# Modulation of three norms in a diffusion backbone: the context half of each chunk on GpSimd, the latent half on ScalarE

## The chip, the cores and the metric

The kernel runs on one core of a Trainium2 chip, as one launch. The metric is the time of one execution in microseconds, measured on the device; the median of three runs of the kernel before is 1165.93 us. A profiled execution is taken besides, and all times inside the kernel come from it.

## The reference, cut to what matters

Two layers work on 256 context tokens and 256 latent tokens of width 1024. Layer 0 mixes with a convolution module, layer 1 with differential attention, and a mixture of 16 experts (two per token) follows each. Ahead of each mixer and of each mixture stands an RMS norm, whose result is modulated per channel, with one shift and scale for the latent tokens and another for the context tokens:

```
def _modulate(h, shift, scale):
    return h * (1 + scale) + shift

h_lat = _modulate(_rms_norm(lat, norm_mix_g[i]), m_lat[0], m_lat[1])
h_ctx = _modulate(_rms_norm(cx, norm_mix_g[i]), m_ctx[0], m_ctx[1])
...
h2_lat = _modulate(_rms_norm(lat, norm_ffn_g[i]), m_lat[3], m_lat[4])
```

The shifts and scales come from a product of SiLU(c) (SiLU(c_ctx) for the context) with `ada_w`. In the last layer only the latent tokens go on to the mixture, so of the four norms with a modulation three work on both kinds of tokens: that ahead of the convolution (`mix0`), that ahead of the first mixture (`ffn0`), and that ahead of attention (`mix1`). The fourth (`ffn1`) and the final norm work on latent tokens alone.

## The kernel before, in words

All arithmetic is float32. Activations lie channel-major in SBUF: X (the residual stream) and H (the input of the next product) are 128 partitions by 8 chunks by 512 tokens; columns 0 to 255 of a chunk are context, 256 to 511 latent. The program of each engine is written out by hand, and semaphores join them; nothing reorders the work at run time, so an engine that waits holds back all that stands behind it in its own program.

A norm over 512 tokens goes through four engines. ScalarE squares X chunk by chunk into V; TensorE sums the squares with a matrix of 1/1024 (L707); ScalarE turns the sum into the factor R with Ln and Exp, a table load (L1122) ahead of each (`take_factor`, L1147 and L1150); VectorE multiplies each of the 8 chunks, H = X times R, 128x512 elements from two SBUF tiles (`norm`, L1383, eight instructions with no wait between them), and counts them in `n_hr`. ScalarE follows: `modulate` (L1158) waits for chunk k and issues two activations on it, context first, then latent, 128x256 elements each, with a per-partition scale from `modA` and a per-partition bias from `mod`; the second counts in `n_h`. The consumer on TensorE waits for `n_h` chunk by chunk: in `mix0` the first product of the convolution (L935, whose first group of 8 chunks takes all 512 columns), in `ffn0` the router (L719, all 512 columns), in `mix1` the first query product (L1006, whose first product takes the 256 latent columns alone). Each float32 matmul shows as two records. In `mix0` the multiplies were done 12 us earlier, and the modulation waits for `modA` (`gain`, L1399), which comes out of the streamed `ada_w` product (L689), a copy, a turn (L700) and an addition (L1393).

What follows each norm: after `mix0`, TensorE makes 8 groups of products, VectorE accumulates filter taps (L1707) into PSUM, and ScalarE and GpSimd share the remaining taps (L1250 makes a product, L580 adds it). After `ffn0`, TensorE turns H into token rows (L671), ScalarE copies the router's result (L1167, behind a table load L1122), VectorE picks experts and places; the list of rows of each expert goes to GpSimd, which gathers them with indirect DMAs (L588). SyncE's queue issues the expert weights in 2 MB pieces (L519): four pieces may go early, and the fifth (`HELD`, L516) waits until the first two gathers have landed. Then 16 experts run on TensorE (L783, L799) as their weights land. After `mix1`, products of queries, keys and values alternate with rotary work and attention.

GpSimd's program is short: it clears UB (L568), issues three loads, adds taps (L580) until 180 us, and then is in `experts(0)` and `experts(1)` with gathers, scatters and waits.

Of the kernel before, what the change touches and what calls it, by code (L numbers as in the profile page):

```python
# [20 lines left out]
ALU = mybir.AluOpType  # L21
ACT = mybir.ActivationFunctionType
# [4 lines left out]
KC = D // P  # L27
SEQ, CTX = 256, 256
NTOK = SEQ + CTX
NT = NTOK // P  # L30
DEPTH = 2
# [172 lines left out]
def build(nc, a, out):  # L204
    with ExitStack() as ctx:
        def sb(name, shape, dt=F32):
            return ctx.enter_context(nc.sbuf_tensor(name, shape, dt))

        def sem(name):
            return ctx.enter_context(nc.semaphore(name))  # L210
# [4 lines left out]
        H = sb("H", [P, KC, NTOK])  # L215
# [12 lines left out]
        mod = [sb(f"mod{l}", [P, MODC, 2]) for l in range(DEPTH)]  # L228
        modA = sb("modA", [P, 2, KC, 2])
# [84 lines left out]
        modA_r, modB_r = sem("modA_r"), sem("modB_r")  # L314
# [18 lines left out]


        n_sq, n_ms, n_hr, n_h = sem("n_sq"), sem("n_ms"), sem("n_hr"), sem("n_h")
        NORM = {k: i for i, k in enumerate(("mix0", "ffn0", "mix1", "ffn1", "fin"))}

        def chunk_done(eng, s, name, k):

            eng.wait_ge(s, NORM[name] * KC + k + 1)  # L340

# [44 lines left out]
        def piece(key):  # L386

            return slot_tile(PLACE[key][0]).rearrange("p (j n) -> p j n", j=KC)

        def landed(eng, key):  # L390
            eng.wait_ge(w_in[PLACE[key][0]], 16 * (PLACE[key][1] + 1))
# [85 lines left out]
        def _(sp):  # L477
# [18 lines left out]
            def experts(l):  # L496
                m = moes[l]

                def load_piece(n):
# [9 lines left out]
                    if n < RING + 3 and slot == NINTH:  # L509
                        if l == 0:  # L510
                            sp.wait_ge(m.hs_w, 16 * TL[0])
                        else:
                            sp.wait_ge(n_ms, NORM["ffn1"] + 1)
                    if n == HELD[l]:
# [37 lines left out]
            for n, (key, _) in enumerate(SEQ_B):  # L552
                if n == 2:
                    load_results(0)
                load(key)
# [11 lines left out]
        def _(pool):  # L567
# [3 lines left out]
            pool.dma_start(rb[:, :], a["router_b"].partition_broadcast(P)).then_inc(rw_in, 16)  # L571
            pool.dma_start(lam[:, :, :].rearrange("p a b -> p (a b)"),
                           a["diff_lambda"].rearrange("l a b -> (l a b)").partition_broadcast(P)).then_inc(lam_in, 16)
            for j in range(KC):
                for i in range(1, MIX_TAPS[j]):
                    n = MIX_ADDS[j] + i - 1
                    pool.wait_ge(tap_m, MIX_OPS[j] + i + 1)
                    if n:
                        pool.wait_ge(tap_s, n)
                    pool.tensor_tensor(Vt[:, j, :], Vt[:, j, :], tap_tmp[:, n % 2, :], ALU.add).then_inc(tap_s, 1)  # L580
# [80 lines left out]
                    pool.nop()  # L661
                pool.wait_ge(m.end, l + 1)

            for l in range(DEPTH):
                experts(l)


        @block.tensor
        def _(pe):
# [3 lines left out]
            def keep_busy(n, bank=0):  # L673

                for _ in range(n):
                    pe.matmul(ps[:, bank, 0:2 * P], ident, C(C_MEAN, 2 * P), start=True, stop=True)  # L676

            def ada_rows(g, first=0, end=KC):

                b = [g >= i for i, _ in BATCHES].count(True) - 1  # L680
                g0, g1 = BATCHES[b]
                key = ada_key(g)
                landed(pe, key)
                if g == g0 and b >= 2 and first == 0:
                    pe.wait_ge(ada_r, b)
                for k in range(first, end):
                    q = k % QUADS
                    at = 2 * (QW // 2 - 1 - (g - g0))
                    mm = pe.matmul(ps[q * QW:(q + 1) * QW, ROWS_BANK[b], :], sc[:, k, at:at + QW], piece(key)[:, k, :],  # L689
                                   start=(g == g0 and k < QUADS), stop=(g == g1 - 1 and k >= QUADS))  # L690
                if end == KC:
                    mm.then_inc(ada_p, 1)
# [17 lines left out]
            def experts(l):  # L710
                m = moes[l]
                T, t0, M, NH = TL[l], T0[l], TM[l], len(moes[l].y_c)
                c0 = t0 * P
                pe.wait_ge(rw_in, 32)
                keep_busy((0, 6)[l])
                for k in range(KC):
                    chunk_done(pe, n_h, f"ffn{l}", k)
                    q, r = k % QUADS, k // QUADS
                    mm = pe.matmul(ps[q * QW:(q + 1) * QW, 3, c0:NTOK], rw[:, k, :], H[:, k, c0:NTOK],  # L719
                                   start=(r == 0), stop=(r == KC // QUADS - 1))  # L720
# [166 lines left out]
                for g in range(KC * T // 2):  # L887
                    st, k = g // KC + t0 // 2, g % KC
# [36 lines left out]
            for j in range(KC):  # L925
                if j >= 2:
                    pe.wait_ge(pw1_g, j - 1)
                for h in (1, 0):
                    key = ("pw1", 0, 2 * h + j // 4)
                    landed(pe, key)  # L930
                    w = piece(key)
                    for k in range(KC):
                        if j == 0 and h:
                            chunk_done(pe, n_h, "mix0", k)
                        mm = pe.matmul(ps[:, 3 + 2 * (j % 2) + h, :], w[:, k, (j % 4) * P:(j % 4 + 1) * P], H[:, k, :],  # L935
                                       start=(k == 0), stop=(k == KC - 1))
                    mm.then_inc(pw1_p, 1)
                if j >= 6:
                    for g in range(2 * j - 8, 2 * j - 6):
                        ada_rows(g)  # L940
# [40 lines left out]
            for g in range(12, 15):  # L981
                ada_rows(g)
            experts(0)


            norm("mix1", Vt, 0, 2)
            def product(i):

                n, r = divmod(i, 12)
                q, g = divmod(r, 4)  # L990
                key = ("qkv", 0, 2 * q + n)
                landed(pe, key)
                bank = (6, 5)[i % 2] if n == 0 else 6
                if i >= 2:
                    pe.wait_ge(prod_c, i - 1 if n == 0 else i)
                if i == 0:
                    keep_busy(9)
                for k in range(KC):
                    if i == 0:
                        chunk_done(pe, n_h, "mix1", k)  # L1000
                    if q == 2:
                        mm = pe.matmul(ps[:, bank, :], H[:, k, g * P:(g + 1) * P], piece(key)[:, k, :],  # L1002
                                       start=(k == 0), stop=(k == KC - 1))
                    else:
                        c0 = 0 if q else CTX
                        mm = pe.matmul(ps[:, bank, c0:NTOK], piece(key)[:, k, g * P:(g + 1) * P], H[:, k, c0:NTOK],  # L1006
                                       start=(k == 0), stop=(k == KC - 1))
                mm.then_inc(prod_p, 1)
# [90 lines left out]
        def _(act):  # L1099
# [36 lines left out]
            def squares(c0, ready):  # L1136
                for k in range(KC):
                    act.wait_ge(*ready(k))
                    act.activation(Vt[:, k, c0:NTOK], X[:, k, c0:NTOK], ACT.Square).then_inc(n_sq, 1)

            def take_factor(name, bank, c0):
# [3 lines left out]
                else:  # L1145
                    act.wait_ge(n_ms, NORM[name] + 1)
                act.activation(R[:, c0:NTOK], ps[:, bank, c0:NTOK], ACT.Ln, bias=epsc[:, 0:1]).then_inc(n_log, 1)  # L1147
# [4 lines left out]
            def modulate(name, l, which, c0):  # L1152

                for k in range(KC):
                    chunk_done(act, n_hr, name, k)
                    for st in range(c0 // CTX, 2):
                        v = H[:, k, st * CTX:(st + 1) * CTX]
                        i = act.activation(v, v, ACT.Identity, bias=mod[l][:, (3 * which) * KC + k, st:st + 1],  # L1158
                                           scale=modA[:, which, k, st:st + 1])
                    i.then_inc(n_h, 1)  # L1160

            def experts(l):
                m = moes[l]
# [111 lines left out]
            for k in range(KC):  # L1275
                act.wait_ge(lnz, k + 1)
                act.activation(H[:, k, :], Vt[:, k, :], ACT.Silu, bias=colB[:, B_LNB + k:B_LNB + k + 1],  # L1277
                               scale=colB[:, B_LNG + k:B_LNG + k + 1]).then_inc(ln_s, 1)
            ada_rows_copy(1)
            act.wait_ge(modA_r, 2)  # L1280
            for j in range(KC):
# [3 lines left out]
                for st in range(2):  # L1285
                    cs = slice(st * CTX, (st + 1) * CTX)
                    i = act.activation(sg[:, j % 2, cs], ps[:, 4 + j % 4, cs], ACT.Identity,
                                       bias=gb2[:, j, st:st + 1], scale=mod[0][:, 2 * KC + j, st:st + 1])
# [67 lines left out]
            squares(CTX, lambda k: (moes[1].mix_x, k + 1))  # L1356
            act.wait_ge(n_ms, NORM["fin"] + 1)
            act.activation(fin_r, ps[:, 2, 0:2], ACT.Ln, bias=epsc[:, 0:1]).then_inc(n_log, 1)
# [9 lines left out]
        def _(v):  # L1368
# [28 lines left out]
            def gain(l, which):  # L1397
                at = (B_FFN if which else B_MIX) + l * KC
                return v.scalar_tensor_tensor(modA[:, which, :, :], mod[l][:, (3 * which + 1) * KC:(3 * which + 2) * KC, :],  # L1399
                                              1.0, colB[:, at:at + KC].unsqueeze(2).to_broadcast([P, KC, 2]), ALU.add, ALU.mult)  # L1400
# [352 lines left out]


            chunk_done(v, n_h, "ffn0", KC - 1)
            gain(1, 0).then_inc(modB_r, 1)
            v.wait_ge(moes[0].mix_x, 2 * KC)
            norm("mix1", 0)
# [101 lines left out]
```

## Time and profile before

| | us |
|---|---|
| three runs | 1162.47, 1165.93, 1167.18 |
| median | 1165.93 |
| the profiled execution's own time | 1167.94 |
| its span in the profile | 1166.3 |

| engine | busy, us | share of the span |
|---|---|---|
| TensorE matmul (PE) | 1042.5 | 89% |
| TensorE weight load (PEld) | 507.2 | 43% |
| VectorE (DVE) | 367.1 | 31% |
| ScalarE (ACT) | 279.5 | 24% |
| GpSimd (POOL) | 195.3 | 17% |

"Busy" counts instructions in execution; PE's ends are modelled, so its 89% is not 89% of its peak. The granted TensorE clock is given as a share of full speed. An engine's name with a q (SPq, POOLq) is its sequencer, which issues DMAs and waits on semaphores. The table says little of the change, since the stages have different limits; the rows further down are read stage by stage.

### The profile page before, as it was taken

To read this page: it belongs to the slowest core of one execution; us is meant where nothing else is said; L and a number is where in the kernel's file an instruction comes from. 1 tells how busy PE (TensorE), PEld (TensorE's weight loads), DVE (VectorE), ACT (ScalarE), POOL (GpSimd) and SP (SyncE) were. 2 spreads that over 40 slices of the span, in tenths; PEclk is the share of its full clock that TensorE was granted. 3 is DMA by queue.
4 is the path that set the end of the run, shared out by engine and by line. 5 is a ranking of instruction groups with operands and counts; after the bars stand their busy time and mean duration, and the time that the engine had idled before them with its cause. 6 is when DMAs were issued, how large, how long until landed. Compare 5 with 4: busy or idle time off the path is not lost.

```text
span 1166.3 us, 12320 instructions
## 1 busy us (share of the span) xinstructions
PE 1042.5 (89%) x4740; PEld 507.2 (43%) x4740; DVE 367.1 (31%) x808; ACT 279.5 (24%) x490; POOL 195.3 (17%) x178
## 2 busy tenths in 40 slices
PE   5699998999999989779779999999898997888778
PEld 3244433443644433233366446444585433333327
DVE  2279996113512111011132104327325211111013
ACT  3346564217010110000024002214522100000003
POOL 2058881000312212111200000000002111111010
PEclk9799999999799999889979999999898999998997
DMA  9952169428699999999583224108438999999932
GB/s 321 385 208 104 41 219 328 173 82 332 249 395 389 390 420 398 384 411 397 197 319 116 72 74 143 40 33 279 154 119 324 401 404 399 404 414 410 420 127 109
DMA packets 64662, 308.62 MB, mean 265 GB/s; under 512 B 6424, under 2 KB 6773, under 8 KB 52306
## 3 DMA queue, kind: packets, MB, share of 16 engines
q1 hardware_dynamic: 56192, 290.47, 64.2%
q0 software_dynamic: 6896, 12.86, 3.3%
q10 hardware_dynamic: 1506, 4.36, 1.0%
q8 instruction: 47, 0.77, 0.3%
q14 instruction: 21, 0.17, 0.0%
HBM read 301.31 MB, written 14.73 MB: 271 GB/s over the span
## 4 chain that ended last, share of the span: by engine, by line
PE 61%; DMA 22%; DVE 9%; ACT 3%; SPq 2%; issue 2%; PEldq 0%; DVEq 0%; POOL 0%; POOLq 0%; ACTq 0%
DMA ring<-in_moe_w_up 16%; PE ps L783 15%; PE ps L799 7%; PE ps L1006 7%; DVE ps L1707 6%; PE ps L671 5%; PE ps L973 5%; PE ps L1002 5%; PE ps L935 4%; DMA H<-in_moe_w_up 3%; PE ps L1071 2%; PE ps L689 2%; SPq L489 2%; DMA ring<-in_ada_w 2%; PE ps L1043 2%
## 5 line engine op out<-in xcount | busy, mean ns | idle before, releaser
L783 PE MATMUL ps<-ring,UB 128*64 128x512 f32 (+1 forms) x1024 | 254.0, 555 | 30.4 <-DMA ring<-in_moe_w_up 18.0
L783 PEld LDWEIGHTS ps<-ring,UB 128*64 128x64 f32 (+1 forms) x1024 | 86.2, 135 | 145.8 <-issue 137.1
L588 POOL DMA_INDIRECT UB<-token_rows,idx x32 | 31.3, 978 | 674.5 <-DVE idx L1505 425.9
L1585 DVE COPY UB<-ps 128x384 f32<-128x384 f32 (+1 forms) x32 | 15.7, 491 | 375.8 <-PE ps L671 375.8
L935 PE MATMUL ps<-H,ring 128*128 128x512 f32 x256 | 112.2, 601 | 1.8 <-ACT H L1158 1.8
L580 POOL TENSOR_TENSOR V<-V,zrow 128x512 f32<-128x512 f32 x77 | 98.0, 1273 | 74.4 <-ACT zrow L1250 64.2
L1190 ACT ACTIVATE sg<-ps 64x512 f32<-64x512 f32 (+1 forms) x46 | 24.1, 525 | 345.4 <-PE ps L783 345.3
L1707 DVE SCALAR_TENSOR_TENSOR ps<-UB,cw,ps 128x512 f32<-128x512 f32 x146 | 99.8, 751 | 1.1
L1006 PE MATMUL ps<-H,ring 128*128 128x256 f32 (+1 forms) x256 | 87.4, 491 | 3.8 <-ACT H L1158 2.8
L799 PE MATMUL ps<-ring,UB 128*64 128x512 f32 (+1 forms) x432 | 82.3, 550 | 2.0 <-issue 2.0
L935 PEld LDWEIGHTS ps<-H,ring 128*128 128x128 f32 x256 | 49.2, 193 | 64.2 <-issue 62.9
L783 PE MATMUL ps<-V,UB 128*64 128x512 f32 (+1 forms) x192 | 65.1, 531 | 5.9 <-DMA W<-in_moe_w_up 5.6
L1006 PEld LDWEIGHTS ps<-H,ring 128*128 128x128 f32 x256 | 47.3, 190 | 39.3 <-issue 30.4
L1250 ACT ACTIVATE zrow<-UB,cw 128x512 f32<-128x512 f32 x77 | 55.1, 720 | 38.7 <-POOL V L580 38.6
L783 PE MATMUL ps<-W,UB 128*64 128x512 f32 (+1 forms) x128 | 52.8, 599 | 12.9 <-DMA ring<-in_moe_w_up 11.4
L616 POOL DMA_INDIRECT expert_rows<-zrow,wrow x32 | 32.1, 1003 | 181.4 <-ACT zrow L1202 138.9
L973 PE MATMUL ps<-H,ring 128*128 128x512 f32 x128 | 55.7, 594 | 1.4 <-ACT H L1277 1.4
L1002 PE MATMUL ps<-ring,H 128*128 128x512 f32 x128 | 56.0, 593 | 0.8 <-ACT W L1312 0.8
L783 PE MATMUL ps<-H,UB 128*64 128x512 f32 (+1 forms) x128 | 48.4, 562 | 8.1 <-DMA ring<-in_moe_w_up 8.1
L1202 ACT COPY zrow<-ps 128x512 f32<-128x512 f32 x32 | 18.8, 587 | 147.9 <-PE ps L799 147.9
L689 PE MATMUL ps<-ring,sc 128*32 128x512 f32 x336 | 45.5, 667 | 8.8 <-DMA ring<-in_ada_w 8.8
L676 PE MATMUL ps<-cst 128*128 128x256 f32 x168 | 42.5, 413 | 10.2 <-POOLq L623 10.2
(231 smaller groups left out, 1169.7 us busy)
## 6 DMA issues: line engine op xcount, KB each, us to landing
ring<-in_moe_w_gate SPq DMA_DIRECT2D x22, 2048.0 KB, 31.4
ring<-in_moe_w_up SPq DMA_DIRECT2D x22, 2048.0 KB, 31.4
ring<-in_ada_w SPq DMA_DIRECT2D x21, 2048.0 KB, 11.7
ring<-in_moe_w_down SPq DMA_DIRECT2D x21, 2048.0 KB, 28.3
ring<-in_conv_pw_w SPq DMA_DIRECT2D x6, 2048.0 KB, 18.9
ring<-in_diff_w_qkv SPq DMA_DIRECT2D x6, 2048.0 KB, 20.0
V<-in_moe_w_up SPq DMA_DIRECT2D x4, 2048.0 KB, 28.6
H<-in_moe_w_down SPq DMA_DIRECT2D x4, 2048.0 KB, 29.3
```

Of the source, the lines that this page charges most:

```text
L580: pool.tensor_tensor(Vt[:, j, :], Vt[:, j, :], tap_tmp[:, n % 2, :], ALU.add).then_inc(tap_s, 1)
L671: return pe.transpose(out, in_, ident[0:n, 0:n])
L676: pe.matmul(ps[:, bank, 0:2 * P], ident, C(C_MEAN, 2 * P), start=True, stop=True)
L689: mm = pe.matmul(ps[q * QW:(q + 1) * QW, ROWS_BANK[b], :], sc[:, k, at:at + QW], piece(key)[:, k, :], start=(g == g0 and k < QUADS), stop= ...
L783: mm = pe.matmul(dst, hT[l][b][:, k * M:(k + 1) * M][:, half_rows(h)], w[:, k, c * n:(c + 1) * n], start=(k == 0), stop=(k == KC - 1))
L799: mm = pe.matmul(down_out(h)[c * n:(c + 1) * n, :], eaT[l][:, k * M:(k + 1) * M][:, half_rows(h)], down[:, k, c * w:(c + 1) * w], start=(k ...
L935: mm = pe.matmul(ps[:, 3 + 2 * (j % 2) + h, :], w[:, k, (j % 4) * P:(j % 4 + 1) * P], H[:, k, :], start=(k == 0), stop=(k == KC - 1))
L973: mm = pe.matmul(ps[:, 4 + j % 4, :], piece(key)[:, k, (j % 4) * P:(j % 4 + 1) * P], H[:, k, :], start=(k == 0), stop=(k == KC - 1))
L1002: mm = pe.matmul(ps[:, bank, :], H[:, k, g * P:(g + 1) * P], piece(key)[:, k, :], start=(k == 0), stop=(k == KC - 1))
L1006: mm = pe.matmul(ps[:, bank, c0:NTOK], piece(key)[:, k, g * P:(g + 1) * P], H[:, k, c0:NTOK], start=(k == 0), stop=(k == KC - 1))
L1250: act.activation(tap_tmp[:, n % 2, :].rearrange("p (s t) -> p s t", s=2), src, ACT.Copy, scale=w).then_inc(tap_m, 1)
L1707: i = v.scalar_tensor_tensor(acc(j), src, w, acc(j), ALU.mult, ALU.add)
```

## The change

In `mix0`, `ffn0` and `mix1` the context half of each chunk goes to GpSimd, as one `tensor_scalar` with two per-partition operands (multiply by `modA`, add `mod`), counted in a new semaphore `n_hp`. ScalarE keeps one activation per chunk, on the latent half. TensorE's consumers wait for both counts, chunk by chunk, and VectorE waits for the last chunk of both before it overwrites `modA` after `ffn0`. GpSimd's three passes stand ahead of the tap additions, of `experts(0)` and of `experts(1)`. `ffn1`, which has no context half, stays as it is but for the loop that it no longer needs.

```diff
--- before.py
+++ after.py
@@ -333,6 +333,7 @@
 
 
         n_sq, n_ms, n_hr, n_h = sem("n_sq"), sem("n_ms"), sem("n_hr"), sem("n_h")
+        n_hp = sem("n_hp")
         NORM = {k: i for i, k in enumerate(("mix0", "ffn0", "mix1", "ffn1", "fin"))}
 
         def chunk_done(eng, s, name, k):
@@ -571,6 +572,16 @@
             pool.dma_start(rb[:, :], a["router_b"].partition_broadcast(P)).then_inc(rw_in, 16)
             pool.dma_start(lam[:, :, :].rearrange("p a b -> p (a b)"),
                            a["diff_lambda"].rearrange("l a b -> (l a b)").partition_broadcast(P)).then_inc(lam_in, 16)
+            def modulate(name, l, which):
+
+                for k in range(KC):
+                    chunk_done(pool, n_hr, name, k)
+                    v = H[:, k, 0:CTX]
+                    pool.tensor_scalar(v, v, modA[:, which, k, 0:1], mod[l][:, (3 * which) * KC + k, 0:1],
+                                       ALU.mult, ALU.add).then_inc(n_hp, 1)
+
+            pool.wait_ge(modA_r, 1)
+            modulate("mix0", 0, 0)
             for j in range(KC):
                 for i in range(1, MIX_TAPS[j]):
                     n = MIX_ADDS[j] + i - 1
@@ -661,8 +672,12 @@
                     pool.nop()
                 pool.wait_ge(m.end, l + 1)
 
-            for l in range(DEPTH):
-                experts(l)
+            pool.wait_ge(modA_r, 2)
+            modulate("ffn0", 0, 1)
+            experts(0)
+            pool.wait_ge(modB_r, 1)
+            modulate("mix1", 1, 0)
+            experts(1)
 
 
         @block.tensor
@@ -715,6 +730,8 @@
                 keep_busy((0, 6)[l])
                 for k in range(KC):
                     chunk_done(pe, n_h, f"ffn{l}", k)
+                    if l == 0:
+                        chunk_done(pe, n_hp, "ffn0", k)
                     q, r = k % QUADS, k // QUADS
                     mm = pe.matmul(ps[q * QW:(q + 1) * QW, 3, c0:NTOK], rw[:, k, :], H[:, k, c0:NTOK],
                                    start=(r == 0), stop=(r == KC // QUADS - 1))
@@ -932,6 +949,7 @@
                     for k in range(KC):
                         if j == 0 and h:
                             chunk_done(pe, n_h, "mix0", k)
+                            chunk_done(pe, n_hp, "mix0", k)
                         mm = pe.matmul(ps[:, 3 + 2 * (j % 2) + h, :], w[:, k, (j % 4) * P:(j % 4 + 1) * P], H[:, k, :],
                                        start=(k == 0), stop=(k == KC - 1))
                     mm.then_inc(pw1_p, 1)
@@ -998,6 +1016,7 @@
                 for k in range(KC):
                     if i == 0:
                         chunk_done(pe, n_h, "mix1", k)
+                        chunk_done(pe, n_hp, "mix1", k)
                     if q == 2:
                         mm = pe.matmul(ps[:, bank, :], H[:, k, g * P:(g + 1) * P], piece(key)[:, k, :],
                                        start=(k == 0), stop=(k == KC - 1))
@@ -1153,11 +1172,9 @@
 
                 for k in range(KC):
                     chunk_done(act, n_hr, name, k)
-                    for st in range(c0 // CTX, 2):
-                        v = H[:, k, st * CTX:(st + 1) * CTX]
-                        i = act.activation(v, v, ACT.Identity, bias=mod[l][:, (3 * which) * KC + k, st:st + 1],
-                                           scale=modA[:, which, k, st:st + 1])
-                    i.then_inc(n_h, 1)
+                    v = H[:, k, CTX:NTOK]
+                    act.activation(v, v, ACT.Identity, bias=mod[l][:, (3 * which) * KC + k, 1:2],
+                                   scale=modA[:, which, k, 1:2]).then_inc(n_h, 1)
 
             def experts(l):
                 m = moes[l]
@@ -1753,6 +1770,7 @@
 
 
             chunk_done(v, n_h, "ffn0", KC - 1)
+            chunk_done(v, n_hp, "ffn0", KC - 1)
             gain(1, 0).then_inc(modB_r, 1)
             v.wait_ge(moes[0].mix_x, 2 * KC)
             norm("mix1", 0)
```

## Rows read from the trace of the kernel before

**Rows 1.** The page, the chain that ended last: shares of the span by engine and line.

```profile
PE 61%; DMA 22%; DVE 9%; ACT 3%; SPq 2%; issue 2%; PEldq 0%; DVEq 0%; POOL 0%; POOLq 0%; ACTq 0%
DMA ring<-in_moe_w_up 16%; PE ps L783 15%; PE ps L799 7%; PE ps L1006 7%; DVE ps L1707 6%; PE ps L671 5%; PE ps L973 5%; PE ps L1002 5%; PE ps L935 4%; DMA H<-in_moe_w_up 3%; PE ps L1071 2%; PE ps L689 2%; SPq L489 2%; DMA ring<-in_ada_w 2%; PE ps L1043 2%
```

**Rows 2.** Windows by stage: length, busy us and count per engine, clock, DMA share, GB/s.

```profile
core 0: us, PE busy (x) PEld busy (x) DVE busy (x) ACT busy (x) POOL busy (x), PEclk, DMA share, GB/s
48.90:66.00 17.10, 15.89 (x33) 7.11 (x34) 0.00 (x0) 9.91 (x18) 0.00 (x0) 0.86 1.05 390
...
309.00:581.00 272.00, 239.71 (x1624) 102.04 (x1624) 51.79 (x119) 24.07 (x46) 46.10 (x48) 0.97 0.96 378
...
620.00:630.00 10.00, 7.20 (x25) 3.81 (x24) 6.17 (x15) 8.51 (x20) 0.00 (x0) 1.00 0.10 39
```

**Rows 3.** The chain around the three norms: start us, length us, what ran.

```profile
48.88 1.10 ACT H L1158 x2
...
50.11 43.29 PE ps L935 x96
...
274.37 7.28 PE ps L719 x16
281.65 1.02 PE ps L671 x8
...
621.04 7.98 ACT H L1158 x16
...
629.06 4.15 PE ps L1006 x18
```

**Rows 4.** Timeline, norm of the first mixture: start, length, instruction, idle time before.

```profile
271.85 4.91 DVE L1383 TENSOR_TENSOR H<-X,R 128x512 f32<-128x512 f32 x8 [9.75 <-ACT R L1150]
272.58 7.97 ACT L1158 ACTIVATE H<-H,mod,modA 128x256 f32<-128x256 f32 x16 [0.83 <-DVE H L1383]
...
279.62 0.14 PEld L719 LDWEIGHTS ps<-H,rw 128*32 128x32 f32 x2 [0.84 <-ACT H L1158]
280.57 1.28 ACT L1122 ACT_TABLE_LOAD   x1
280.60 0.14 PEld L719 LDWEIGHTS ps<-H,rw 128*32 128x32 f32 x2 [0.84 <-ACT H L1158]
...
281.86 0.59 ACT L1167 COPY R<-ps 128x512 f32<-128x512 f32 x1
```

**Rows 5.** Timeline, norm ahead of attention: VectorE's multiplies.

```profile
620.25 4.90 DVE L1383 TENSOR_TENSOR H<-X,R 128x512 f32<-128x512 f32 x8 [8.83 <-ACT R L1150]
```

**Rows 6.** The line L1158: duration of one activation, all 56.

```profile
L1158 ACT ACTIVATE H<-H,mod,modA x56: 583/584/602, 48.9 to 876.2; 128x256 f32<-128x256 f32 x56
```

**Rows 7.** GpSimd's instructions by line and shape: busy us, mean ns of one.

```profile
L580 POOL TENSOR_TENSOR V<-V,zrow 128x512 f32<-128x512 f32 x77 | 98.0, 1273 | 74.4 <-ACT zrow L1250 64.2
...
L568 POOL MEMSET UB<- 128x4576 f32 x1 | 3.9, 3911 | 0.3 <-POOLq L1849 0.3
...
L1849 POOL MEMSET const-float32-1.0<- 128x1 f32 x1 | 0.1, 101 | 0.0
```

**Rows 8.** The page's costliest groups: VectorE's filter taps.

```profile
L1707 DVE SCALAR_TENSOR_TENSOR ps<-UB,cw,ps 128x512 f32<-128x512 f32 x146 | 99.8, 751 | 1.1
```

**Rows 9.** Timeline, first gathers and the weight pieces that wait for them.

```profile
298.03 1.04 POOL L588 DMA_INDIRECT UB<-token_rows,idx  x1 [118.58 <-DVE idx L1505]
...
299.37 0.97 POOL L588 DMA_INDIRECT UB<-token_rows,idx  x1 [0.31 <-issue]
...
304.02 0.33 SPq L519 DMA_DIRECT2D ring<-in_moe_w_up  x1
```

**Rows 10.** Windows of 2 us at the start of the first product.

```profile
50.00:52.00 2.00, 1.89 (x3) 0.89 (x4) 0.00 (x0) 2.00 (x5) 0.00 (x0) 0.50 1.06 358
...
54.00:56.00 2.00, 2.00 (x6) 0.87 (x5) 0.00 (x0) 2.00 (x5) 0.00 (x0) 1.00 1.05 394
```

## The prediction

> **What bounds the kernel now.** I read the chain of waits first. TensorE holds 61% of it, DMAs 22%, VectorE 9%, ScalarE 3%, GpSimd nothing [rows 1]. The windows by stage say where: in the layer-0 experts the DMA queues are at 0.96 and PE is busy 240 of 272 us; at the norm ahead of attention the DMA share is 0.10, so no transfer is waited for there [rows 2]. The mean over the span says nothing of this change, which touches three short stretches. For those I read the chain in order of time: at each norm, modulation L1158 feeds TensorE, and TensorE resumes 0.04 to 0.14 us after it [rows 3]. In `ffn0` the chain names L719 with 7.28 us for 16 records, but that is not the router's own pace: its weight loads come 0.98 us apart per chunk and each pair waits 0.84 us for L1158 [rows 4]. So in `ffn0` and `mix1` ScalarE sets the pace. What else is in each stretch matters too: VectorE's eight multiplies begin just before and take 4.91 us [rows 4], 4.90 us in `mix1` [rows 5].
>
> **What ScalarE's half is worth.** Sixteen activations take 7.97 us [rows 4], so one every 0.498 us and a chunk every 0.996 us; one alone lasts 0.584 us [rows 6]. From the start of the multiplies to the last chunk modulated it is 272.58 + 7.97 - 271.85 = 8.70 us in `ffn0`, and 621.04 + 7.98 - 620.25 = 8.77 us in `mix1` [rows 3 to 5]. With one activation per chunk ScalarE could do a chunk in 0.50 us, but chunks come from VectorE every 0.61 us (4.91/8). VectorE is late next. If GpSimd costs nothing, the last chunk is ready at 4.91 + 0.05 (the usual step between engines) + 0.58 = 5.54 us, a gain of 3.16 and 3.23 us.
>
> **GpSimd's price.** The trace has no `tensor_scalar` on GpSimd. Its nearest rows: a memset of 4576 columns takes 3.911 us, one of a single column 0.10 us, and an addition of two 512-column tiles 1.273 us [rows 7]. Taking 0.10 us as fixed, a column costs 0.83 ns where nothing is read and 2.29 ns where two tiles are. For 256 columns with one tile read that bounds the streaming at 0.21 and 0.59 us. I take 0.33 us, somewhat under the middle (0.40), since the two tiles of the addition compete and a single one does not; with the fixed part 0.43 us. The lower end of the whole operation is 0.31 us, the upper 1.27 us, if the addition's time hardly shrinks with its columns. A price below zero is excluded: the work doesn't exist there now.
>
> **The overlap.** The 77 additions of GpSimd ran beside VectorE without showing it, but VectorE's work there was taps with one operand in SBUF and the other in PSUM [rows 7, 8]. The multiplies H = X times R have both operands in SBUF [rows 4], and GpSimd would read SBUF at the same time. No row shows this pair, so its cost is bounded: from nothing (a chunk per 0.61 us) to complete turns (a chunk per 0.61 + 0.33 = 0.94 us). I take turns, because the only free overlap that the rows show is with the other kind of VectorE instruction, which can't vouch for this one. With turns the multiplies end at 0.61 + 7 x 0.94 = 7.19 us, ScalarE's last half 0.63 us later at 7.82 us, GpSimd's at 7.67 us. Gain: 0.88 us in `ffn0`, 0.95 us in `mix1`. The Trainium skill, SBUF — State Buffer, section "Who interferes with whom", says that a VectorE instruction with two SBUF inputs contends with a GpSimd instruction that reads SBUF, that the pair is held for a whole instruction, and that whoever comes second is blocked. By that rule the sum is the one with turns or worse, 1163.7 us or later; without it, 1159.1 us. No run here shows it yet.
>
> **`mix0`.** The multiplies are long over, so there is no overlap to pay. TensorE waits only for the first chunk: two activations in 1.10 us [rows 3]. After the change ScalarE's one takes 0.60 with its step and GpSimd's 0.43, side by side, so the first product starts 0.50 us earlier. From there it is TensorE's own pace: 96 records in 43.29 us, 0.90 us per chunk of two [rows 3], above GpSimd's 0.43, and ScalarE's 0.50. The granted clock is 0.50 (1.2 GHz) at 50 to 52 us and 1.00 (2.4 GHz) from 54 us [rows 10]; if the rise keeps its place in time, the half microsecond won is worth only 0.25 us. Between 0.25 and 0.50 I take 0.4. A late landing of weights could eat it, since the DMA queues are full there [rows 2]: lower end 0.
>
> **What else it touches.** Waits on TensorE: 24 more, one per chunk and norm, ahead of each matmul that waits for ScalarE anyway; the sequencer takes them while it is idle. Cover gone, at 0.02 to 0.05 us each (the steps of the chain), they would cost under 1 us. ScalarE gives up 24 activations; its next work in `ffn0`, a table load of 1.28 us and the copy L1167 at 281.86 us, comes as early as the router allows, since load and router ended together before [rows 4]. GpSimd's queue: the three passes are ahead of the tap additions, which wait for the first product anyway, of the gathers and of `experts(1)`. The gathers matter: the first starts at 298.03 us [rows 9], 17 us after the pass, and waits for VectorE's list, not for GpSimd. VectorE's wait ahead of the second gain lies in the middle of 272 us of experts. No DMA is added or moved. All this costs 0.
>
> **Is a gain passed on?** After `ffn0` the next stop is the fifth weight piece, issued at 304.02 us when the two gathers have landed [rows 9]. The gathers follow from the router by TensorE and VectorE steps, so they come earlier by the same amount, and with them the whole stream of weights, which sets the 272 us behind it. After `mix1` the stage is TensorE's alone. I pass every gain on in full.
>
> **The sum.** 0.4 + 0.88 + 0.95 = 2.2 us. The profiled execution took 1167.94 us, with 1166.3 us of span, so it would take 1165.7; it stands 2.0 us above the median of the runs, 1165.93 us. Taken off the median, the forecast is 1163.7 us, 0.2% less.
>
> **The rivals.**
> - Free overlap. The gain is 0.4 + 3.16 + 3.23 = 6.8 us: 1159.1 us. For it: the additions beside the taps lasted 1.27 us throughout; a GpSimd operation of up to 0.61 us is then hidden by VectorE's pace. Against: two SBUF operands. Chance 0.27.
> - GpSimd kept out until the multiplies are over. VectorE's eight have no wait between them, so GpSimd may get no turn. Its eight then run behind: 4.95 + 8 x 0.45 = 8.55 us, a gain of 0.15 and 0.22 us, in all 0.8 us: 1165.1 us. TensorE would stand idle over 3 us meanwhile, and each microsecond of work at half clock afterwards costs half of it. Chance 0.13.
> - A slow GpSimd operation, which ends slower than before. At 1.27 us per chunk, without turns, the last chunk is ready at 0.61 + 0.05 + 8 x 1.27 = 10.8 us: 2.1 us lost in `ffn0` and in `mix1`, and 0.9 in `mix0`, where the eighth chunk is ready at 48.88 + 10.2 = 59.0 us when TensorE (some 2 chunks in the 4 us at half clock, then 0.90 us each) wants it near 58: 1171.0 us. With turns 14.4 us per norm: 1178.2 us. It decides from 1.0 us per operation without turns and from 0.58 with them. Against it: the memset's rate. Chance 0.08.
> - The gain does not arrive: the stream of weights or a later wait takes it back: 1165.9 us. Against: rows 9. Chance 0.05.
>
> **How the numbers follow.** Turns have 0.47 and 1163.7 us, the likeliest. Its own range, with GpSimd's streaming between 0.21 and 0.59 us, is 8 x 0.12 = 1.0 us less to 8 x 0.26 = 2.1 us more for each of two norms: 1161.7 to 1167.9. 0.5% is 5.8 us, about what a measurement of this kernel can tell from no change; the three runs spread over 4.7 us. Faster by over 0.5%: most of free overlap (0.18) and a little of turns with a quick GpSimd (0.04), 0.22. Slower: the slow operation and half-clock work behind an idle TensorE, 0.09. Within: 0.69. The range takes the free overlap in with some spread of the runs, 1158, and the upper end of turns, 1168; the slow operation stays out.
>
> **What would show it.** In the profile after, L1158 on 256 columns appears 32 times instead of 56, and GpSimd has 24 `tensor_scalar`. Right: they last 0.3 to 0.55 us in `mix0`; the eight multiplies of `ffn0` and `mix1` stretch from 4.9 to about 7.2 us; from their start to the last chunk 7.8 us; the fifth weight piece at 303 us. Wrong: multiplies still 4.9 us (free overlap; 5.5 us to the last chunk), GpSimd's first operation ending only after the eighth multiply (kept out), or operations near 1 us, or the fifth piece where it was.

## The result, and the profile after

The changed kernel takes 1169.91 us in the median of 20 runs (1164.8 to 1174.2), the kernel before 1167.33 us in the median of 20 runs interleaved with them. The ratio is 1.0027, with a 95% interval of 1.0016 to 1.0037: slower, by some 3.2 us (1.9 to 4.3). The forecast was 0.2% faster, and the range ended at 1168.0.

The profiled execution has a span of 1166.7 us against 1166.3, which alone would show nothing. The stretches do. First `mix1`, where the loss is; the timeline after, around the norm ahead of attention (start us, length, engine, line, what; in brackets the idle time before and what ended it):

```profile
621.35 5.30 DVE L1400 TENSOR_TENSOR H<-X,R 128x512 f32<-128x512 f32 x8 [9.06 <-ACT R L1169]
622.14 2.35 ACT L1176 ACTIVATE H<-H,mod,modA 128x256 f32<-128x256 f32 x4 [0.89 <-DVE H L1400]
622.26 7.63 POOL L580 TENSOR_SCALAR H<-H,modA,mod 128x256 f32<-128x256 f32 x8 [37.19 <-DVE H L1400]
624.26 0.67 PE L1025 MATMUL ps<-H,ring 128*128 128x256 f32 x2 [1.79 <-POOL H L580]
...
624.68 1.80 ACT L1176 ACTIVATE H<-H,mod,modA 128x256 f32<-128x256 f32 x3 [0.20 <-DVE H L1400]
626.26 9.68 PE L1025 MATMUL ps<-H,ring 128*128 128x256 f32 x30 [1.33 <-POOL H L580]
...
632.52 0.37 ACT L1325 COPY UB<-ps 128x256 f32<-128x256 f32 x1 [4.57 <-PE ps L1025]
```

Line 1400 is the multiply, 580 GpSimd's new operation, 1176 ScalarE's half, 1025 the first query products. The multiplies last 5.30 us where they had 4.90 [rows 5]. GpSimd's eight operations take 7.63 us, and the copy of the first product comes at 632.52, which is 11.17 us behind the first multiply. In before that copy stood at 629.80, 9.55 us behind it:

```profile
629.80 0.37 ACT L1308 COPY UB<-ps 128x256 f32<-128x256 f32 x1 [0.60 <-PE ps L1006]
```

TensorE's 30 records from 626.26 on take 9.68 us. The windows of 2 us say why (length; busy us and count of PE, PEld, DVE, ACT, POOL; granted clock, DMA share, GB/s):

```profile
622.00:624.00 2.00, 0.47 (x3) 0.06 (x1) 2.00 (x5) 1.86 (x4) 1.74 (x1) 1.00 0.09 35
624.00:626.00 2.00, 0.67 (x2) 0.30 (x2) 2.00 (x4) 1.80 (x4) 2.00 (x2) 0.82 0.00 0
626.00:628.00 2.00, 1.74 (x4) 1.16 (x5) 1.61 (x6) 1.38 (x4) 2.00 (x4) 0.50 0.00 0
628.00:630.00 2.00, 2.00 (x7) 1.55 (x6) 0.38 (x2) 0.00 (x0) 1.89 (x4) 0.50 0.00 0
630.00:632.00 2.00, 2.00 (x6) 1.64 (x5) 0.00 (x0) 0.00 (x0) 0.00 (x0) 0.50 0.00 0
632.00:634.00 2.00, 2.00 (x10) 1.71 (x10) 0.00 (x0) 0.37 (x1) 0.00 (x0) 0.98 0.00 0
```

TensorE was busy 0.47 and 0.67 us of two windows while it waited for GpSimd. In the second of them the granted clock fell (0.82 is that window's mean) to 0.50, which is 1.2 GHz, and it stayed there over the rest of the first product, until 632 us. In before it was 1.00 there throughout [rows 2].

How GpSimd fell behind shows in `ffn0`, taken in stretches of one microsecond, so that its operations stand singly:

```profile
271.08 1.89 POOL L580 TENSOR_SCALAR H<-H,modA,mod 128x256 f32<-128x256 f32 x1 [93.25 <-DVE H L1400]
```

```profile
272.96 2.02 POOL L580 TENSOR_SCALAR H<-H,modA,mod 128x256 f32<-128x256 f32 x1
```

VectorE's multiplies in two such stretches, three and then two of them:

```profile
270.82 1.89 DVE L1400 TENSOR_TENSOR H<-X,R 128x512 f32<-128x512 f32 x3
```

```profile
272.63 1.48 DVE L1400 TENSOR_TENSOR H<-X,R 128x512 f32<-128x512 f32 x2
```

GpSimd's first two operations last 1.89 and 2.02 us. Three multiplies keep their usual pace while the first of them waits; only the one that begins at 272.63 is drawn out, as the next begins 0.80 us behind it. In `mix0`, with no multiply running, the eight take 4.33 us, 0.54 each:

```profile
47.95 4.04 ACT L1176 ACTIVATE H<-H,mod,modA 128x256 f32<-128x256 f32 x8 [1.79 <-DVE modA L1416]
48.03 4.33 POOL L580 TENSOR_SCALAR H<-H,modA,mod 128x256 f32<-128x256 f32 x8 [41.04 <-DVE modA L1416]
48.81 13.75 PE L953 MATMUL ps<-H,ring 128*128 128x512 f32 x28 [1.45 <-POOL H L580]
```

The shortest, median and longest of all 24 are in the answer on line 580 (duration ns min/median/max, first and last start):

```profile
L580 POOL TENSOR_SCALAR H<-H,modA,mod x24: 552/557/2023, 48.0 to 629.3; 128x256 f32<-128x256 f32 x24
```

So GpSimd's operation costs 0.55 us alone and up to 2.02 us beside multiplies, which follow each other every 0.61 us. The difference, 1.3 to 1.5 us, is waiting, over the time of two multiplies. The Trainium skill, SBUF — State Buffer, "Who interferes with whom", says that a VectorE instruction with two SBUF inputs contends with a GpSimd instruction that reads SBUF, and that the order of issue decides who blocks. The trace agrees that the pair contends. On the order it differs: by the recorded starts GpSimd's operation began at 271.08, and the multiplies that began behind it, at 271.42 and 272.02, went first.

`ffn0` still wins a little, since its router is soon done once the chunks are ready:

```profile
270.21 5.30 DVE L1400 TENSOR_TENSOR H<-X,R 128x512 f32<-128x512 f32 x8 [9.75 <-ACT R L1169]
```

```profile
271.08 7.57 POOL L580 TENSOR_SCALAR H<-H,modA,mod 128x256 f32<-128x256 f32 x8 [93.25 <-DVE H L1400]
...
275.12 4.68 PE L736 MATMUL ps<-H,rw 128*32 128x512 f32 x14 [0.99 <-POOL H L580]
...
279.85 0.59 ACT L1184 COPY R<-ps 128x512 f32<-128x512 f32 x1 [2.40 <-PE ps L736]
...
297.43 1.22 DVE L1512 TENSOR_TENSOR UB<-rk,cst 128x1024 f32<-128x1024 f32 x1
297.48 2.02 POOL L599 DMA_INDIRECT UB<-token_rows,idx  x1 [0.31 <-issue]
...
302.81 0.33 SPq L520 DMA_DIRECT2D ring<-in_moe_w_up  x1
```

```profile
272.00:274.00 2.00, 1.61 (x10) 0.14 (x2) 2.00 (x4) 1.80 (x4) 2.00 (x2) 1.00 1.03 442
274.00:276.00 2.00, 1.01 (x3) 0.14 (x2) 1.51 (x3) 1.80 (x4) 2.00 (x3) 1.00 0.99 426
276.00:278.00 2.00, 2.00 (x8) 0.56 (x8) 0.00 (x0) 1.43 (x2) 2.00 (x4) 1.00 1.02 434
```

The first fence has the multiplies, the second the chain from GpSimd to the fifth weight piece, the third the windows. The granted clock stays at 1.00 in them. The copy of the router's result comes 279.85 - 270.21 = 9.64 us behind the first multiply, 10.01 before (281.86 - 271.85, [rows 4]). But the fifth weight piece is issued 32.60 us behind it, where it was 32.17 [rows 4, 9]: the second gather's instruction took 2.02 us instead of 0.97. It began 0.05 us after a VectorE operation with two SBUF operands (L1512). In before both began at 299.37 [rows 9]:

```profile
299.37 1.26 DVE L1495 TENSOR_TENSOR UB<-rk,cst 128x1024 f32<-128x1024 f32 x1
```

### The profile page after: what moved, and what is told of

Read it like the earlier page. It is cut to its first block, busy times and chain, and to the rows that moved or that the text cites. A ratio compares the mean times of both kernels' runs of the same rounds, so it can differ in the third digit from the quotient of the medians.

```text
span 1166.7 us, 12346 instructions
## 1 busy us (share of the span) xinstructions
PE 1036.5 (89%) x4740; PEld 505.1 (43%) x4740; DVE 367.9 (32%) x808; ACT 269.6 (23%) x466; POOL 216.2 (19%) x202
## 4 chain that ended last, share of the span: by engine, by line
PE 59%; DMA 24%; DVE 9%; ACT 3%; issue 2%; SPq 2%; POOL 1%; DVEq 0%; PEldq 0%; POOLq 0%; ACTq 0%
DMA ring<-in_moe_w_up 15%; PE ps L800 14%; PE ps L1025 7%; PE ps L816 6%; DVE ps L1724 6%; PE ps L991 5%; PE ps L1021 5%; PE ps L686 5%; PE ps L953 4%; DMA W<-in_moe_w_up 3%; DMA H<-in_moe_w_up 3%; PE ps L1090 2%; PE ps L704 2%; DMA ring<-in_ada_w 2%; SPq L490 2%
## 5 line engine op out<-in xcount | busy, mean ns | idle before, releaser
L580 POOL TENSOR_SCALAR H<-H,modA,mod 128x256 f32<-128x256 f32 x24 | 19.5, 828 | 171.5 <-DVE H L1400 130.4
```

## The experiments

Each ran in five rounds beside the kernel before, on the same chip; ratios are to before, with a 95% interval. The first four, the next four and the last two ran on three different chips, so kernels of different groups are compared by their ratios alone. Three theories stood at the start. A: the loss is made in `mix1`, by TensorE's half clock. B: each pass beside multiplies costs something by contention. C: the stream of expert weights takes back what is won ahead of it.

**One norm at a time.** ScalarE keeps both halves in the others. Here are the main lines for `mix0`, against the change; the other two are alike, and all waits for GpSimd go by `SPLIT` too:

```diff
+        SPLIT = ('mix0',)
...
-            modulate("ffn0", 0, 1)
...
-            modulate("mix1", 1, 0)
...
-                    v = H[:, k, CTX:NTOK]
...
+                    for st in range((1 if name in SPLIT else c0 // CTX), 2):
+                        v = H[:, k, st * CTX:(st + 1) * CTX]
...
```

> GpSimd takes the context half in mix0 alone; ffn0 and mix1 are as before. Theory A (the loss is made in mix1, where TensorE stood idle behind GpSimd and its clock fell to 1.2 GHz): this one is 0.4 to 0.7 us faster than before, GpSimd's operations 0.55 us each as in the profile after, the first sigmoid (L1252 after) 9.5 to 9.9 us behind modA where it was 10.3. Theory B (each of the three passes costs something, by contention of VectorE and GpSimd): also no loss here, since no multiply runs beside the pass. Theory C (anything won ahead of the experts is taken back by the weight stream): within 0.3 us of before.

> GpSimd takes the context half in ffn0 alone. Theory A: multiplies 5.3 us instead of 4.9, GpSimd's first operation about 1.9 us, the copy of the router's result 9.6 us after the first multiply where it was 10.0; time within 0.5 us of before. Theory B: slower by about 1 us, since VectorE and GpSimd block each other here as they do in mix1. Theory C: within 0.3 us of before whatever the router does, and the fifth weight piece's landing decides.

> GpSimd takes the context half in mix1 alone. Theory A: slower by 1.6 us or more; granted clock 0.50 from about 4 to 10 us behind the first multiply, the first copy of a query product 11.2 us behind the first multiply where it was 9.55. Theory B: slower by about 1 us, the same as ffn0 alone. Theory C: also slower, as nothing behind mix1 waits for a weight stream before the second experts, or within 0.3 us if that stream takes it up.

Measured: `mix0` alone 0.9996 (0.9978 to 1.0015), `ffn0` alone 1.0015 (0.9998 to 1.0032), `mix1` alone 1.0025 (1.0008 to 1.0043). Only `mix1` is clear of none, and by itself it gives the size of the whole loss, 2.9 us (0.9 to 5.0). Its profile repeats the stretch: clock 0.50 from 626 to 632 us, first copy 11.36 us behind the first multiply (621.38):

```profile
632.74 0.37 ACT L1329 COPY UB<-ps 128x256 f32<-128x256 f32 x1 [4.77 <-PE ps L1027]
```

`ffn0` alone has the copy of the router 9.61 us behind, as expected. Its time is 1.7 us above before, from 0.2 less to 3.7 more, so it can't be told from none, nor from the 1 us of theory B. Theory B is weakened, not refuted: it wanted the same loss in `ffn0` as in `mix1`, and the intervals overlap.

`mix0` alone missed its expectation in the profile: the first sigmoid came 10.67 us behind modA, not 9.5 to 9.9 (10.43 before). Over the profiles of this case it is 9.71 to 10.67 us in six kernels with `mix0` on GpSimd and 10.03 to 10.82 in six without. Most of that spread goes with the clock. In every profile the first product of the convolution runs its first part at half clock, from its start or within 0.4 us of it, and how long differs. In windows of one microsecond (us; the time at half clock is an estimate from their means):

| kernel | first product starts behind modA | at half clock from there | first sigmoid behind modA |
|---|---|---|---|
| before | 1.45 | 3.7 | 10.43 |
| `mix1` alone | 1.45 | 4.5 | 10.82 |
| the change | 1.07 | 3.0 | 9.71 |
| `mix0` alone | 1.06 | 5.0 | 10.67 |

At half clock the first product's weight loads follow each other every 0.85 us, at full clock every 0.43 us, so half of the third column comes off the last. That leaves 8.6 us in the first two kernels and 8.2 in the last two, and the same 8.6 and 8.2 in the other eight. So the pass in `mix0` wins 0.38 us at its start, in every profile, and a clock that rises later can hide it.

**The wait moved.** In `mix1` the first four products read latent columns alone. Against the change:

```diff
                     if i == 0:
                         chunk_done(pe, n_h, "mix1", k)
+                    if i == 4:
                         chunk_done(pe, n_hp, "mix1", k)
```

> The change as made, but in mix1 TensorE waits for GpSimd only ahead of the first key product, the first that reads context columns; the four query products before it read latent columns alone. Theory A: the clock stays at 1.00, the first copy of a query product comes about 6 to 7 us behind the first multiply (9.55 before, 11.2 after), GpSimd's last chunk is ready long before it is wanted; against the change as made this wins 4 us or more, against before it is 1 to 3 us faster. Theory B: it wins less than 1 us against the change as made, since the multiplies still take 5.3 us. Theory C: the win of mix1 arrives, as TensorE alone sets the pace behind it.

Measured: 0.9993 (0.9976 to 1.0010), whose interval lies below that of the change. The first copy comes 6.73 us behind the first multiply (621.45), and the clock stays at 1.00, with TensorE busy 1.90 us of the window in which it was busy 0.67 in the change:

```profile
624.00:626.00 2.00, 1.90 (x7) 0.89 (x6) 2.00 (x4) 1.80 (x4) 2.00 (x2) 1.00 0.00 0
```

GpSimd is as late as ever (7.61 us for its eight):

```profile
622.37 7.61 POOL L580 TENSOR_SCALAR H<-H,modA,mod 128x256 f32<-128x256 f32 x8 [38.39 <-DVE H L1401]
```

```profile
622.89 8.71 PE L1026 MATMUL ps<-H,ring 128*128 128x256 f32 x32 [0.32 <-ACT H L1177]
```

```profile
628.18 0.37 ACT L1326 COPY UB<-ps 128x256 f32<-128x256 f32 x1
```

So the loss lay in TensorE's wait for GpSimd and what followed from it, not in what the pass does to VectorE, whose multiplies still take 5.30 us. Against before 1 to 3 us were expected; 0.8 us were measured, from 2.8 less to 1.2 more than before, which doesn't settle it.

**TensorE kept busy.** The wait stays, and 8 more idle matmuls, whose results nobody reads, fill it: 4 ahead of the first chunk's wait and 4 ahead of the second's:

```diff
                 if i == 0:
-                    keep_busy(9)
+                    keep_busy(13)
                 for k in range(KC):
                     if i == 0:
+                        if k == 1:
+                            keep_busy(4)
```

> The change as made, with 8 more idle matmuls of TensorE in mix1: 4 ahead of the first chunk's wait and 4 ahead of the second's. Half-clock theory: the clock stays at 1.00 through the first query product, whose copy comes 9.2 to 9.6 us behind the first multiply (11.2 after), since the last chunk is ready after 8.5 us; 1.5 to 2 us less than the change as made. Contention theory alone, with the clock no part of it: the copy stays at 11.2 us, as GpSimd is as late as before.

Measured: 0.9981 (0.9968 to 0.9994). GpSimd's eight still take 7.63 us, but the first copy comes 628.79 - 619.39 = 9.40 us behind the first multiply and the clock stays at 1.00:

```profile
622.00:624.00 2.00, 1.93 (x10) 1.54 (x9) 2.00 (x4) 1.80 (x4) 2.00 (x2) 1.00 0.00 0
624.00:626.00 2.00, 1.80 (x9) 1.06 (x7) 1.66 (x6) 1.43 (x4) 2.00 (x4) 1.00 0.00 0
626.00:628.00 2.00, 2.00 (x9) 1.09 (x8) 0.39 (x2) 0.00 (x0) 1.94 (x4) 1.00 0.00 0
628.00:630.00 2.00, 2.00 (x10) 1.74 (x10) 0.00 (x0) 0.37 (x1) 0.00 (x0) 1.00 0.00 0
```

The waiting itself is thus no loss against before (9.40 to 9.55); 1.77 us of the stretch is the half clock. The ratio lies 0.46% below that of the change, which is 5.4 us (3.4 to 7.3, an estimate from the two intervals), where 1.5 to 2 us were expected; the rest of this difference is not explained by the stretch. That this kernel is faster than before, by 2.2 us, is not explained either.

**The multiplies' second operand out of SBUF.** The factor R is written to the PSUM bank in which its sum stood, so that nothing reads two SBUF tiles beside GpSimd.

```diff
-                act.activation(R[:, c0:NTOK], R[:, c0:NTOK], ACT.Exp, scale=-0.5).then_inc(n_inv, 1)
+                to = ps[:, bank, c0:NTOK] if name in ("mix0", "ffn0", "mix1") else R[:, c0:NTOK]
+                act.activation(to, R[:, c0:NTOK], ACT.Exp, scale=-0.5).then_inc(n_inv, 1)
...
+                r = ps[:, 2, c0:NTOK] if name in ("mix0", "ffn0", "mix1") else R[:, c0:NTOK]
...
-                    v.tensor_tensor(H[:, k, c0:NTOK], X[:, k, c0:NTOK], R[:, c0:NTOK], ALU.mult).then_inc(n_hr, 1)
+                    v.tensor_tensor(H[:, k, c0:NTOK], X[:, k, c0:NTOK], r, ALU.mult).then_inc(n_hr, 1)
```

Three kernels have it: the change, the change with the wait moved, and the kernel before as a control.

> The change as made, but the norm's factor R stands in a PSUM bank in the three norms, so that VectorE's multiplies have one operand in SBUF and one in PSUM. Contention theory (GpSimd's operation and a multiply with two SBUF operands block each other): GpSimd's operations all last 0.55 us and follow the multiplies at their pace, multiplies stay at 4.9 us; router copy 6.9 us behind the first multiply (10.0 before, 9.6 after), first copy of a query product 6.3 to 6.5 us behind (9.55 before, 11.2 after); clock stays at 1.00; 5 to 7 us less than the change as made, 3 to 5 us less than before. Rival (GpSimd is slow at starting such operations whatever VectorE does): first operation still about 1.9 us, times as in the profile after.

> Factor in PSUM and, in mix1, the wait for GpSimd only ahead of the first key product. If GpSimd keeps VectorE's pace, the later wait adds nothing: the first copy of a query product 6.3 to 6.5 us behind the first multiply as with the factor in PSUM alone, the time the same within 0.5 us, 3 to 5 us less than before. If GpSimd still lags, this one is the faster of the two by the lag.

> The kernel before with the factor in PSUM and nothing on GpSimd. Contention theory: no difference, as nothing contended in before: multiplies 4.9 us, router copy 10.0 us and first query copy 9.55 us behind the first multiply, time within 0.5 us of before. Rival (a PSUM operand alone makes multiplies faster or slower): the multiplies change, and with the factor in PSUM part of the win or loss is theirs.

Measured: the change with it 0.9968 (0.9951 to 0.9984), with the wait moved too 0.9954 (0.9939 to 0.9969), before with it 0.9992 (0.9975 to 1.0010). The first two of these are of 8 and 6 runs, the others of 12. All 24 operations of GpSimd in the change with the factor in PSUM now last 0.55 us, and they keep the multiplies' pace:

```profile
L580 POOL TENSOR_SCALAR H<-H,modA,mod x24: 545/554/557, 49.1 to 626.1; 128x256 f32<-128x256 f32 x24
```

```profile
621.13 4.87 DVE L1402 TENSOR_TENSOR H<-X,ps 128x512 f32<-128x512 f32 x8 [8.46 <-ACT ps L1170]
```

```profile
622.04 4.62 POOL L580 TENSOR_SCALAR H<-H,modA,mod 128x256 f32<-128x256 f32 x8 [38.22 <-DVE H L1402]
```

```profile
621.91 4.72 ACT L1177 ACTIVATE H<-H,mod,modA 128x256 f32<-128x256 f32 x8 [0.88 <-DVE H L1402]
...
627.51 0.37 ACT L1326 COPY UB<-ps 128x256 f32<-128x256 f32 x1
```

The router's copy comes 6.82 us behind the first multiply, the first query copy 6.38 us (6.30 with the wait moved), as expected. In the control the two stand at 10.00 and 9.55 us (first multiply at 622.33), so the place of the operand does nothing by itself:

```profile
631.88 0.37 ACT L1309 COPY UB<-ps 128x256 f32<-128x256 f32 x1 [0.60 <-PE ps L1006]
```

This settles the contention: with one operand moved to PSUM it is gone, and GpSimd is not slow of itself. That the wait moved besides adds nothing was expected; the two ratios differ by 0.14%, within both intervals. The version with both edits is faster than before by 5.4 us (3.6 to 7.1), and its interval lies wholly below that of the change.

**Is a gain passed on?** The factor in PSUM, with one norm split, and in `mix1` with the wait moved:

```diff
+        SPLIT = ('ffn0',)
```

```diff
+        SPLIT = ('mix1',)
```

> Factor in PSUM, GpSimd's half in ffn0 alone. Both theories have the router's copy 6.8 us behind the first multiply (10.0 before) and the fifth weight piece issued 30.4 us behind it (32.2 before). Passed on: the time is 2 to 3 us less than before. Taken back by the weight stream: the stretch from the fifth piece to the first multiply of mix1 grows from 316 to 319 us, and the time is within 1 us of before.

> Factor in PSUM, GpSimd's half in mix1 alone, with the wait for it ahead of the first key product. The first copy of a query product 6.3 us behind the first multiply (9.55 before). Nothing between mix1 and ffn1 waits for a stream, so the win of 3.2 us arrives at least at ffn1's first multiply (247.5 to 249 us behind mix1's, 251 to 252 before); passed on to the end, the time is 3 us less than before; taken back by the second stream of weights, less than 1.

Measured: `ffn0` 0.9990 (0.9969 to 1.0012), `mix1` 0.9977 (0.9962 to 0.9993). In `mix1` 3.3 us won in the stretch (6.29 against 9.55) arrive as 2.7 us, 0.8 to 4.4. In `ffn0` 3.2 us in the stretch (6.82 against 10.01) arrive as 1.2 us, and the interval reaches from 3.6 less to 1.4 more. The profiles have, between first multiplies (us):

| kernel | first multiply of `ffn0` to fifth piece | from there to first multiply of `mix1` | from there to first multiply of `ffn1` |
|---|---|---|---|
| before | 32.17 | 316.23 | 251.96 |
| the change | 32.60 | 318.54 | 253.91 |
| `mix0` alone | 32.73 | 318.19 | 252.16 |
| `ffn0` alone | 32.45 | 316.14 | 251.28 |
| `mix1` alone | 32.05 | 317.69 | 254.23 |
| wait moved | 32.40 | 318.62 | 249.55 |
| TensorE kept busy | 32.49 | 316.38 | 251.11 |
| factor in PSUM, before | 32.44 | 318.77 | 250.77 |
| factor in PSUM, change | 30.41 | 319.23 | 248.99 |
| factor in PSUM, wait moved | 30.39 | 319.24 | 247.41 |
| factor in PSUM, `ffn0` alone | 30.63 | 317.94 | 251.21 |
| factor in PSUM, `mix1` alone | 32.21 | 319.81 | 246.78 |

The first column shows a place where part of `ffn0`'s gain stops. With 3.2 us won at the router's copy, the fifth piece comes only 1.4 to 2.1 us earlier. Two parts of the reason show in the first gather, here in the change with the factor in PSUM:

```profile
295.15 1.70 POOL L599 DMA_INDIRECT UB<-token_rows,idx  x1 [18.13 <-DMA token_rows<-V]
```

It waited for the DMA that writes the token rows, where in before it waited for VectorE's list [rows 9], and it lasted 1.70 us, where before it lasted 1.04; why it lasted longer is not shown. The second column spreads over 3.7 us, also between kernels that do the same there, so one profile each can't tell whether the stream takes back more. Theory C stays open for `ffn0`. For `mix1` the runs speak against it: its gain has arrived at `ffn1` (246.78, where five kernels with nothing new in `mix1` have 250.77 to 252.16; more than the 3.3 us won, and more than the 247.5 to 249 expected), and the lower end for the whole time, 0.8 us, is little under the 1 us that C allowed.

## Why the prediction was wrong

- **What bounds each stretch** was right: once VectorE's multiplies no longer kept GpSimd out, the last chunk followed them, and 3.2 us were won in `ffn0` and in `mix1`, the 3.16 and 3.23 us of the rival with free overlap.
- **GpSimd's price**: 0.43 us taken, 0.55 us measured, inside the bounds of 0.31 and 1.27. The addition's row weighed more than I gave it. This term alone takes the forecast gain away: with 0.55 us, and so 0.45 of streaming, turns give 0.61 + 7 x (0.61 + 0.45) = 8.03 us for the multiplies and 8.63 us for GpSimd's last chunk, against 8.70 and 8.77 before. The rival with a slow operation put the limit at 0.58 us with turns; the same sum gives 0.56.
- **The overlap** failed in its mechanism. That VectorE and GpSimd block each other was right. That they take turns one for one was not. GpSimd waited over two multiplies' time per operation, so of its eight only two were done when the multiplies were over, the third was under way, and five followed at 0.54 us. Its last was ready 8.44 us behind the first multiply in `ffn0` (271.08 + 7.57 - 270.21) and 8.54 in `mix1`, not 7.67. By that time alone it could have been turns at the true price; the multiplies decide, which took 5.30 us and not 7.19 or 8.03. It was nearer to the rival in which GpSimd is kept out (8.55 us). The gain of `ffn0` at the router's copy was 0.37 instead of 0.88 us.
- **The wait in `mix1`** is the step that turned a small gain into a loss. It was costed as 0 because the matmul waits for ScalarE anyway, but GpSimd was the later of the two. I did not ask which columns the first product reads. It reads none of GpSimd's, and moving the wait to where they are read undid the loss with GpSimd as late as before.
- **TensorE's clock** was put at nothing in the sum. The rival with GpSimd kept out said that TensorE would stand idle and that each microsecond of work at half clock would cost half of it, but no such cost went into its 1165.1 us. The clock decides: in `mix1` the first copy came 1.62 us later than before instead of 0.95 sooner. With TensorE kept busy it came 0.15 us sooner. In `ffn0` TensorE waited as well, and its clock stayed at 1.00, so that stretch took no such harm.
- **`mix0`**: 0.4 us taken. The first product starts 0.38 us earlier, not 0.50, and is worth that 0.38 us where the clock rises alike; over the profiles the rise varies by more.
- **Is a gain passed on?** Not in full. "By the same amount" missed a second input of the first gather, the token rows that a DMA writes. In the change, with 0.37 us won, it did not bind; with 3.2 us won it left 1.4 to 2.1.
- **The sum**: `mix1` explains 1.6 us to its first copy, and 1.95 us up to `ffn1`'s first multiply (253.91 against 251.96 us behind its own); by the two kernels that have the loss (254.07 in the mean) against five with nothing new there (251.48) it is 2.6 us. `ffn0` adds 0.43 us up to the fifth piece: its 0.37 us won, less some 0.8 for the second gather. The pass beside it is not needed for that, since with `mix0` alone on GpSimd that gather also lasted 2.03 us, and with `mix1` alone 0.97. `mix0` gives 0.38 back. That makes 2.0 us, or 2.7 with the means. The change as a whole lost 3.2 (1.9 to 4.3); what remains lies within the interval and is not settled.
- **A sign that came true by luck**: the fifth weight piece, forecast at 303 us, was issued at 302.81. But `ffn0`'s first multiply came 1.64 us earlier in that profile (270.21 against 271.85), and behind it the piece was 0.43 us later than before, not earlier.
- **The range** ended at 1168.0. It took in the upper end of GpSimd's price with turns, but no case in which TensorE's clock falls. The nearest case was given 0.13 at 1165.1 us and should have had a price above before.

## What to carry to other kernels

Before work is handed to GpSimd beside VectorE, look at what VectorE reads. Here eight multiplies with two SBUF operands stretched GpSimd's 0.55 us to 2.02, and one operand in PSUM brought it back to 0.55. Put the wait for a slow helper where its result is first read, not where its fast partner's is: here that won back the whole loss. A wait on TensorE can cost more than itself. Here waits of 1.79 and 1.33 us put the work behind them at half clock, for 1.77 us more, and filler matmuls in the gap, or products that need not wait for GpSimd, kept the clock at 1.00.

## What the runs showed of the hardware that was not expected

- One GpSimd `tensor_scalar` on 128x256 with two per-partition operands costs 0.55 us, 0.54 from one to the next.
- Eight back-to-back multiplies with two SBUF operands let only two of GpSimd's operations finish in their time (1.89 and 2.02 us for 0.55), and lose little themselves: 5.30 us for 4.90. Multiplies that began behind GpSimd's waiting operation went ahead of it.
- An indirect DMA's instruction on GpSimd lasted 2.02 to 2.03 us where it began 0.03 to 0.05 us after a VectorE operation with two SBUF operands and 1.22 us of length (five profiles), and 0.97 to 0.98 us where both began within 0.01 us. This pair was found in the profiles and not tried by itself.
